# A one-chip decoder layer in fp32: the order of TensorE's small products, one gemm of 1024 columns for two of 512, and the memory values evicted by heads

**Trace summary.** One profiled execution on the slowest core, in us unless ns is written; L12 is line 12 of the kernel. 1 busy time (PEld: TensorE's weight loads), 2 busy tenths in 40 slices (PEclk: granted clock), 3 DMA queues, 4 the chain that ended last, 5 costly groups with the idle time before them and its releaser, 6 DMA issues.

```text
span 215.8 us, 4334 instructions; the slowest of 8 cores (214.2 to 215.8 us)
## 1 busy us (share of the span) xinstructions
PE 207.5 (96%) x1349; PEld 141.8 (66%) x1349; DVE 89.4 (41%) x167; ACT 78.4 (36%) x160; POOL 39.4 (18%) x61
## 2 busy tenths in 40 slices
PE   6999999999999999999999999989999999999991
PEld 2789988865886788867588677775333334456870
DVE  2799755845773735366436365212101001010101
ACT  2898246235665554416444161121030010400002
POOL 6599824400050500010102001000000000000000
PEclk9999999999999999999999999999999999999999
DMA  5999999999999999743999998999999999999901
GB/s 152 249 314 296 324 293 325 332 353 340 324 336 345 294 310 329 263 156 109 349 289 326 270 335 288 322 320 339 286 349 346 353 315 314 330 351 321 351 11 49
DMA packets 20501, 62.90 MB, mean 291 GB/s; under 512 B 2304, under 2 KB 4608, under 8 KB 20480
## 3 DMA queue, kind: packets, MB, share of 16 engines
q1 hardware_dynamic: 20160, 61.98, 88.1%
q0 software_dynamic: 176, 0.52, 1.0%
q10 hardware_dynamic: 144, 0.13, 0.2%
HBM read 62.36 MB, written 0.26 MB: 290 GB/s over the span
## 4 chain that ended last, share of the span: by engine, by line
PE 72%; SPq 11%; DMA 9%; issue 2%; ACT 2%; DVE 1%; ACTq 0%; DVEq 0%
PE bank L1318 34%; DMA first_x_raw<-in_w 9%; PE bank L1310 7%; PE bank L1312 7%; PE bank L1311 7%; SPq L629 5%; PE bank L1325 4%; PE bank L1377 4%; SPq L635 4%; PE bank L1570 2%; PE bank L1541 2%; PE bank L1379 2%; SPq L639 2%; PE bank L1628 1%; PE bank L1536 1%
## 5 line engine op out<-in xcount | busy, mean ns | idle before, releaser
L1022 DVE SCALAR_TENSOR_TENSOR w_halves<-w_raw,head,w_halves 128x512 fp32r<-128x512 f32 (+2 forms) x35 | 25.6, 755 | 19.6 <-ACT w_halves L782 19.4
L782 ACT ACTIVATE w_halves<-w_raw,head 128x512 fp32r<-128x512 f32 (+2 forms) x35 | 21.3, 627 | 14.3 <-DMA w_raw<-in_w 7.0
L661 POOL TENSOR_TENSOR stat<-stat,neg_half 128x1 f32<-128x1 f32 (+3 forms) x8 | 6.5, 814 | 82.6 <-DVE stat L1274 36.9
L1310 PE MATMUL bank<-w_halves,xt 128*128 128x512 f32 (+1 forms) x56 | 20.0, 357 | 0.0
L1312 PE MATMUL bank<-w_halves,xt 128*128 128x512 f32 (+1 forms) x56 | 19.6, 351 | 0.0
L1311 PE MATMUL bank<-w_halves,xt 128*128 128x512 f32 (+1 forms) x56 | 19.6, 350 | 0.0
L1149 DVE SCALAR_TENSOR_TENSOR hidden<-bank,stat,silu 128x512 f32<-128x512 f32 (+1 forms) x3 | 2.1, 706 | 33.7 <-PE bank L1318 33.7
L1318 PE MATMUL bank<-w_raw,h_t 128*64 128x512 f32 (+2 forms) x72 | 15.6, 552 | 0.0
L1310 PE MATMUL bank<-xt,w_halves 128*128 128x512 f32 x32 | 12.8, 400 | 0.0
L1311 PE MATMUL bank<-xt,w_halves 128*128 128x512 f32 x32 | 12.5, 391 | 0.0
L1312 PE MATMUL bank<-xt,w_halves 128*128 128x512 f32 x32 | 12.5, 391 | 0.0
(11 more groups left out here) (293 smaller groups left out, 403.0 us busy)
## 6 DMA issues: line engine op xcount, KB each, us to landing
w_raw<-in_w SPq DMA_DIRECT2D x49, 512.0 KB, 16.7
late_x<-in_w SPq DMA_DIRECT2D x19, 512.0 KB, 11.6
w_raw<-in_w SPq DMA_DIRECT2D x10, 384.0 KB, 13.3
late_km<-in_w SPq DMA_DIRECT2D x4, 512.0 KB, 10.9
late_vm<-in_w SPq DMA_DIRECT2D x4, 512.0 KB, 14.6
x_raw<-in_xt SPq DMA_DIRECT2D x7, 256.0 KB, 7.3
first_x_raw<-in_w SPq DMA_DIRECT2D x3, 512.0 KB, 19.6
late_mem<-in_w SPq DMA_DIRECT2D x3, 512.0 KB, 13.1
```

The lines of the kernel that those rows point to most:

```text
L661: return pool.tensor_tensor(dst, src, neg_half[:, 0:src.shape[1]], ALU.pow)
L782: act.activation(halves(n)[0], raw(n), ACT.Copy, scale=gains[:, g:g + 1]).then_inc(w_hi, 1)
L1022: dve.scalar_tensor_tensor(lo, raw(n), gains[:, g:g + 1], hi.bitcast(F32), ALU.mult, ALU.subtract).then_inc(w_lo, 1)
L1310: pe.matmul(dst, lhs[0], rhs[0], start=first, stop=False, skip_group_check=True)
```

**Starting point.**

- median of 3 runs: 217.02 us (216.75 to 217.37)
- the profiled execution's own time: 217.4 us
- its span (slowest core; all 214.2 to 215.8): 215.8 us
- TensorE matmul busy: 207.5 us (96%), 1349 instructions
- VectorE, ScalarE, GpSimd busy: 89.4, 78.4, 39.4 us
- mean granted clock of TensorE, by core: 0.992 to 0.999
- DMA: 62.90 MB, mean 291 GB/s
- chain that ended last: PE 72%, DMA queue issue 11%, DMA 9%, issue 2%, ScalarE 2%, VectorE 1%

**Computes.**

```python
def reference(x, mem, ...):
    h = x
    h = h + _hybrid_mixer(_rmsnorm(h, mix_norm_g), ...)         # MLA (8 heads) and forgetting attention (8 heads), then w_out
    h = h + _memory_cross_attention(_rmsnorm(h, mem_q_norm_g), mem, mem_kv_norm_g, w_mq, w_mkv, w_mo)
    h = h + _swiglu(_rmsnorm(h, ffn_norm_g), w_gate, w_up, w_down)   # D_FF = 2816
    return _rmsnorm(h, final_norm_g)

def _memory_cross_attention(xn, mem, mem_g, w_mq, w_mkv, w_mo):
    q = (xn @ w_mq).reshape(b, s, 4, 128)
    kv = (_rmsnorm(mem, mem_g) @ w_mkv).reshape(b, m, 4, 256)
    k, v = kv[..., :128], kv[..., 128:]
    p = softmax(q k^T * 128 ** -0.5)
    return (p v).reshape(b, s, 512) @ w_mo
```

**Patch.** In STEPS: `x stats` (12 one-column products) goes from the middle of the `cq` gemm to ahead of it, and ahead of `masks` on VectorE; `h sum` 0 goes from ahead of `mq` to behind it; `hT` 1 0 goes one piece forward in `mo1`; `h sum` 1 goes to directly behind `hT` 1 1; `ffT` 0 leaves `up1` and stands beside `ffT` 1 in `up2`. The mixer's second output gemm, two of 512 columns (32 records of 256 columns), becomes one of 1024 (16 of 512) with one addition to the residual. ScalarE's eviction of the first memory value bank, one instruction of 512 columns, becomes two of 256 by head, with a semaphore on the first, and the product with it waits for each head's part by itself.

```diff
-STEPS += gemm("kf0", KD - 1) + take("ckvf") + [("masks",)] + gemm("cq", 0, 4) + [("x stats",)] + gemm("cq", 4) + take("cq")
+STEPS += gemm("kf0", KD - 1) + take("ckvf") + [("x stats",), ("masks",)] + gemm("cq") + take("cq")
...
-STEPS += gemm("mk", 6, 7) + gemm("wom0") + take("wom0") + gemm("wom1") + take("wom1") + gemm("mk", 7)
-STEPS += [("hT", 0, 0), ("hT", 0, 1)] + take("mk") + gemm("mv", 0, 1) + [("h sum", 0)] + gemm("mq") + gemm("mv", 1, 2) + take("mq")
+STEPS += gemm("mk", 6, 7) + gemm("wom") + take("wom") + gemm("mk", 7) + [("hT", 0, 0), ("hT", 0, 1)] + take("mk")
+STEPS += gemm("mv", 0, 1) + gemm("mq") + [("h sum", 0)] + gemm("mv", 1, 2) + take("mq")
...
-STEPS += [("MPV",)] + gemm("mo0") + take("mo0") + gemm("mo1", 0, 3) + [("hT", 1, 0)] + gemm("mo1", 3) + take("mo1")
-STEPS += gemm("gate0", 0, 3) + [("hT", 1, 1)] + gemm("gate0", 3, 4)
+STEPS += [("MPV",)] + gemm("mo0") + take("mo0") + gemm("mo1", 0, 2) + [("hT", 1, 0)] + gemm("mo1", 2) + take("mo1")
+STEPS += gemm("gate0", 0, 3) + [("hT", 1, 1), ("h sum", 1)] + gemm("gate0", 3, 4)
 for _j in range(len(FF_GROUPS)):
     _g = 4 if _j == 0 else 0
-    STEPS += gemm(f"gate{_j}", _g, _g + 1) + (take(f"up{_j - 1}") if _j else []) + ([("h sum", 1)] if _j == 0 else [])
+    STEPS += gemm(f"gate{_j}", _g, _g + 1) + (take(f"up{_j - 1}") if _j else [])
     STEPS += gemm(f"gate{_j}", _g + 1) + gemm(f"up{_j}", 0, 1) + take(f"gate{_j}") + gemm(f"up{_j}", 1, 2)
-    STEPS += ([("ffT", _j - 1)] if _j else []) + gemm(f"up{_j}", 2)
+    STEPS += ([("ffT", 0), ("ffT", 1)] if _j == 2 else []) + gemm(f"up{_j}", 2)
...
-                        act.activation(mv[:, 0, :], src[:, :], ACT.Copy,
-                                       scale=st(M_RSTD)).then_inc(read(("mv", 0), "ACT"), 1)
+                        for h in range(2):
+                            to, of = (x.rearrange("p (s h n) -> p s h n", s=2, h=2)[:, :, h, :] for x in (mv[:, 0, :], src[:, :]))
+                            act.activation(to, of, ACT.Copy,
+                                           scale=st(M_RSTD)).then_inc(read(("mv", 0), "ACT") if h else mv_half, 1)
...
                     for m in range(NM):
-                        pe.wait_ge(*taken(("mv", m), "DVE" if m else "ACT"))
+                        if m:
+                            pe.wait_ge(*taken(("mv", 1), "DVE"))
                         for h in range(2):
+                            if m == 0 and h == 0:
+                                pe.wait_ge(mv_half, 1)
+                            elif m == 0:
+                                pe.wait_ge(*taken(("mv", 0), "ACT"))
```

More of the change, by code:

```diff
@@ L51 @@
          "vf": (512, KD, 2), "uq": (768, 3, 1), "uk": (512, CKV, 2), "uv": (512, CKV, 2), "mk": (512, KD, 2),
-         "mv": (512, KD, 2), "wof": (1024, PAIRS, 1), "mq": (512, KD, 2)}
+         "mv": (512, KD, 2), "wof": (1024, PAIRS, 1), "wom": (1024, PAIRS, 1), "mq": (512, KD, 2)}
 for _h in range(2):
-    GEMMS |= {f"wom{_h}": (HALF, PAIRS, 2), f"mo{_h}": (HALF, H_MEM, 2), f"down{_h}": (HALF, D_FF // P, 2)}
+    GEMMS |= {f"mo{_h}": (HALF, H_MEM, 2), f"down{_h}": (HALF, D_FF // P, 2)}
 for _j, (_f0, _w) in enumerate(FF_GROUPS):
@@ L68 @@
            "wof": [(("wof",), ("DVE",))], "mq": [(("mq",), ("DVE",))]}
-for _name in ("wom0", "wom1", "mo0", "mo1", "down0", "down1"):
+for _name in ("wom", "mo0", "mo1", "down0", "down1"):
     RESULTS[_name] = [((_name,), ("DVE",))]
@@ L123, with added @@
 LAST = len(H_READER) - 1
-ADDED = ("wom", "mo", "down")
+def added(which, half):
+    return "wom" if which == 0 else f"{('mo', 'down')[which - 1]}{half}"
 def begins(step):
@@ L497, in build @@
         w_loaded = {i: sem(f"w_loaded{i}") for i in sorted({SLOT_OF[n] for n in range(NS) if SLABS[n][0] not in PARTED})}
+        mv_half = sem("mv_half")
         first_w_hi, w_hi, w_lo, w_used = sem("first_w_hi"), sem("w_hi"), sem("w_lo"), sem("w_used")
@@ L865, in _ @@
                             act.activation(junk[:, 0:1], ones[:, :], ACT.Sqrt)
-                    elif name == "wom1":
-                        act.wait_ge(*taken(("wom1",), "DVE"))
+                    elif name == "wom":
+                        act.wait_ge(*taken(("wom",), "DVE"))
                         act.activation(junk[:, :], resid[:, :], ACT.Square, scale=1.0 / 32, accum_out=st(H_MS)).then_inc(h_squared, 1)
@@ L960, in _ @@
                     i = step[1]
-                    act.wait_ge(*taken((ADDED[i] + "1",), "DVE"))
+                    act.wait_ge(*taken((added(i, 1),), "DVE"))
                     if 0 < i < LAST:
@@ L1121, in _ @@
                         add_to_resid(("wof",), slice(0, HALF), st(MIX_RSTD + FOX))
-                    elif name[:-1] == "wom":
-                        half = int(name[-1])
+                    elif name == "wom":
                         dve.wait_ge(*taken(("wof",), "DVE"))
                         dve.wait_ge(mix_rstd, 2)
-                        add_to_resid((name,), slice(half * 256, half * 256 + 256), st(MIX_RSTD + MLA))
+                        add_to_resid((name,), slice(0, HALF), st(MIX_RSTD + MLA))
                     elif name == "mq":
@@ L1133, in _ @@
                         half = int(name[-1])
-                        dve.wait_ge(*taken((("wom" if name[:-1] == "mo" else "mo") + name[-1],), "DVE"))
+                        dve.wait_ge(*taken(("wom",) if name[:-1] == "mo" else ("mo" + name[-1],), "DVE"))
                         add_to_resid((name,), slice(half * 256, half * 256 + 256))
@@ L1434, in _ @@
                         pe.wait_ge(mem_lo, i // 4 + 1)
-                    elif i == 0 and name in ("wof", "wom0"):
+                    elif i == 0 and name in ("wof", "wom"):
                         pe.wait_ge(*taken(("mixT", FOX if name == "wof" else MLA), "DVE"))
@@ L1598, in _ @@
                     dst = claim(step)
-                    pe.wait_ge(*taken((f"{ADDED[which]}{half}",), "DVE"))
+                    pe.wait_ge(*taken((added(which, half),), "DVE"))
                     transposes(dst, [resid[:, c * P:(c + 1) * P] for c in range(2 * half, 2 * half + 2)]).then_inc(full(step), 1)
@@ L1681, in weight_pieces @@
            "mq": sided(w["w_mq"][0], BY_SIDE, halved(256)),
-           "wof": sided(w["w_out"][0], mixer_rows(FOX), halved(HALF))}
+           "wof": sided(w["w_out"][0], mixer_rows(FOX), halved(HALF)), "wom": sided(w["w_out"][0], mixer_rows(MLA), halved(HALF))}
     parts = lambda half: [slice(s * HALF + half * 256, s * HALF + half * 256 + 256) for s in range(SIDES)]
     for half in range(2):
-        out[f"wom{half}"] = sided(w["w_out"][0], mixer_rows(MLA), parts(half))
         out[f"mo{half}"] = sided(w["w_mo"][0], [P * (2 * s + h) for h in range(2) for s in range(SIDES)], parts(half))
```

**Effect.** Run time stayed within half a per cent, down by 0.48%.

The kernel after takes 216.2 us (median of 14 undisturbed runs, 215.61 to 217.28) against 217.4 us for the kernel before in the same series (16 runs, 216.75 to 218.38): ratio 0.9952, 95% interval 0.9936 to 0.9968, which is 1.0 us less; the two medians alone lie 1.2 us apart. The medians over all 22 runs, 216.82 and 217.61 us, also hold runs in which a die ran at a lower clock, and are not used. The profiled execution took 216.74 us, with spans of 213.3 to 215.1 us by core (before 214.2 to 215.8).

What follows compares the result with a forecast made beforehand. The prediction took TensorE, busy for 207.5 of 215.8 us, to bound the kernel. Its terms, 0.25 + 0.31 + 0.16 + 0.15 + 0.05, summed to 0.92 us saved, giving 216.1 us, range 215.4 to 216.8.

Steps and rivals of the forecast that it cites:

- Turning the residual one piece sooner: Before the first gate piece: its 0.31 us wait for the turned residual was to go whole.
- Second sum of squares behind the turnings: In the first gate gemm: standing alone it costs 0.31 us, behind the turnings about half, so 0.15 us gained.
- the hidden units' turnings side by side: Ahead of the down gemm: eight turnings together take 1.02 us where twice four take 1.18, so 0.16 us gained.
- Values evicted by heads: At the product with the memory values: with half a bank evicted it starts perhaps 0.25 us sooner.
- just in time: At the product with the memory values: the second value bank, from VectorE, was to come without holding it up.
- First sum of squares behind the query product: In the memory part: a small gain of 0.05 us, as that product meets the turned residual just as it is written.
- the wide output gemm: The mixer's second output gemm: same columns, 3.58 us for 16 records against 3.60 for 32, so no gain.
- The turning of the query: In the memory part: feared to wait 0.5 us or more for the late first sum, towards 216.8 us; same time 0.32.
- Sums over x: Moved out of a gemm: some 0.3 us saved at 33 us, expected lost at 52.85 us in a longer TensorE wait.
- Weights arrive ahead of it: From about 53 to 210 us: TensorE hardly waits, since the DMA queue mostly waits for slots.

**Why the prediction was right, and which of its steps weren't.**

The prediction was 216.1 us, 0.92 us less than before, by TensorE's stream getting shorter. Measured was a ratio of 0.9952 (0.9936 to 0.9968), 1.0 us less. **The main cause is the one it named: fewer stops in TensorE's stream between the memory's output gemm and the down gemm.** From the start of the memory's output gemm to the first gate piece TensorE needs 4.07 us where it needed 4.50, and from the turning in the gate gemm to the down gemm 36.92 us where it needed 37.72 (37.57 on two cores), on every core of every profile of the changed order at a clock near full. (A piece is the part of a gemm that uses 128 rows of the weights, a turning a transpose on TensorE.) These two make 1.23 us; the other parts behind 66 us take back 0.16. The total came out close partly by luck, since errors of its terms cancelled.

- *Turning the residual one piece sooner, 0.31 us.* Right in kind, too small: 0.43 us. The wait that the row showed was 0.31 us. The other 0.12 is overlap: the first gate piece now starts 0.13 us before the last matmul ahead of it ends, as successive matmuls do in these traces.
- *Second sum of squares behind the turnings, 0.15 us, and the hidden units' turnings side by side, 0.16 us.* Mis-sized: together 0.80 us. From the turning in the gate gemm to the gate piece that stood behind the sum it was 2.70 us and is 2.25, so 0.45 for the sum. The gate piece that needs the turned residual starts 0.4 us after VectorE's copy of it ends, 1.38 us behind the turning before and 1.39 after, and the sum now stands within that time. Another 0.05 us is the piece behind the sum, which ran longer before. The turnings gave the rest, 0.30: four of them added 0.74 us to the stream, eight add 1.18, while by the chain that ended last they take 0.59 and 1.02. A stop in this stream, where two matmuls of 64 columns run side by side, costs more than its own entry in the chain. The Trainium skill, "TensorE: Matmul & The Clock Gate", section "Step-by-step: what each phase is for", says that the drain of one matmul overlaps the fill of the next in a stream, which an isolated one can't hide; the rows agree: in this stream matmuls whose records last 0.59 us start every 0.43 us.
- *Values evicted by heads, 0.25 us.* 0.10 us. On core 2 the product starts 0.21 us sooner, then stops for 0.09 us at the second value bank, whose copy ends at 143.72 us. The prediction had called that bank "just in time"; it was late.
- *First sum of squares behind the query product, +0.05, and the wide output gemm, nothing.* Wrong in sign: 0.28 us lost. From the first turning of the residual to the second memory value piece TensorE needed 5.97 us and needs 6.25. The columns cost the same (3.58 against 3.60 us), but the addition takes 0.75 us in place of 0.48, and behind it hang ScalarE's square, the splitting of the next weights on ScalarE and VectorE, and only then the copy of the turned residual. That copy starts 1.63 us behind the turning, not 1.36, and TensorE stands idle for 0.41 us ahead of the query product. With the output gemm in two again the stretch took 5.98 us; with the sum put back ahead of the product and the wide gemm kept, 6.24, on a core at a granted clock of 1.00 there. So the wide gemm's addition is the loss, and the place of the sum is worth nothing. The step that failed counted a merged gemm on TensorE alone. The turning of the query, which the prediction feared for, didn't wait.
- *Sums over x: gained at 33 us and lost at 52 us.* The gain is there, 0.35 us on all cores. Lost it is only on cores whose weights come late: four of eight waited 0.26 to 0.85 us for the scaled query in one profile of the kernel after, none in the other. The forecast read one core as all of them; seven of eight before didn't wait there.
- *"Weights arrive ahead of it."* True in the profile of the kernel before: its last down product, the last of the eight matmuls on the last weights, started 2.3 to 4.1 us behind the landing of these weights, and the shortest distance in any trace is 0.84. But that left only 1.5 us on the tightest cores for a saving of up to 1.4. After the change one of eight was at 0.84 us. With the late part of the change alone (residual turned sooner, second sum and turnings moved) on another chip, where the last weights landed at 207 to 210 us, it was six of eight, the slowest core among them: ratio 1.002 (1.000 to 1.004), although the fastest core was 1.0 us faster. The whole change with the output gemm in two, on the same chip, had five of eight there, and the ratio was 1.0002 (0.997 to 1.003). With half of the down weights left in memory nothing waits there, and the change took 1.5 us off the median core at a clock near full (215.2 to 213.7 us), against 1.1 us (215.0 to 213.9) with all of them.

How far the measured 1.0 us holds on other chips stays open. Three series with a clock near full gave 0.9952 and 0.9969 (0.9937 to 1.0002) for the whole change and 1.002 for its late part alone, the last in the one with the late landings. The traces tie the lost gain to these landings, but the kernel before was not traced on that chip, so it isn't shown that the chip and not the changed order made them late. Nor do the last weights alone set the slowest core: in the two profiles of the kernel after the slowest core started its last down product 1.03 and 2.09 us behind the landing. And no series shows the late part by itself taking time off the slowest core; what shows that part at work is the two stretches, and the fastest core.

**What to carry to other kernels.**

Before an order is tightened, compare for every core when the last transfer lands and when it is used: as long as it lands no sooner, that distance, less the shortest one that a waiting core shows (0.84 us here), is all that a faster engine can gain, and by core it differed here from 1.5 to 3.3 us. Small products in this long stream of matmuls were cheapest side by side, or where they cover an eviction that the stream would wait for. A merged gemm also merges its eviction, and what stands in the queues behind that eviction starts later by the difference.

**What the runs showed of the hardware.**

- A core held up by its weights started the first of the eight matmuls on the last weights 0.13 to 0.14 us after they landed, and the last of them 0.84 us after, in all fourteen cases, in four profiles.
- From 150 to 180 us the transfers of core 2 before moved 329 GB/s with the DMA engines busy for 0.99 of the time, and core 4 of the late part alone 325 GB/s at 0.99, so next to no transfer time was left there in which a core that had fallen behind could catch up. The Trainium skill, "HBM Reference", section "Specifications (TRN2)", gives about 358 GB/s to each core of a pair when both stream; here all stream, and the highest of the 40 slices of the span, 5.4 us each, are 353 GB/s before and after, which agrees.
- The same kernel differs by chip: the kernel before had its slowest core at 215.7 us on one chip and at 216.7 us on another, medians of 5 and 21 runs, at clocks near full on both.
